# Two-layer hybrid decoder step in float32 on one core: block placement at the start, the engine that builds one tensor, and extra TensorE products

## What was changed

1. Every one of the 16 "ss" blocks gets a place: four in the ring, twelve in tensors that are unused so early. Their loads wait for no use. TensorE's order at the start changes with it, and the first two tiles of "u0" and "u1" are projected after block 11.
2. At the start VectorE copies the turned input to `xT` (ScalarE did), ScalarE squares it from PSUM, the higher powers of the scan's factor come after the second half of the norm.
3. Layer 1's `Gm` is built by VectorE, in four parts between its other work of layer 1; GpSimd's loop goes. TensorE's `kernels()` of layer 1 comes after the projection of "k", and "rope 3" and the `w_lo` of "k" stand inside the scan.
4. `stay_busy(bank, n)` issues n products of constants into a bank that nobody reads yet, ahead of waits of TensorE: at the start, ahead of the root of layer 1's norm, of the scan's output, of one set of probabilities and of "glu0".

```diff
-EARLY = (["ss0", "ss1", "u0", "u1"], ["u2", "u3", "u0", "u1"])
+EARLY = (["ss4", "ss5", "u0", "u1"] + [f"ss{m}" for m in range(6, 16)], ["u2", "u3", "u0", "u1"])
...
+        spare += [Toep[:, 0:8, :].rearrange("p g q -> p (g q)"), R1[:, 2560:2560 + D],
+                  pt[:, :, :].rearrange("p n x -> p (n x)"), scan[:, :, :].rearrange("p n x -> p (n x)")]
...
+            def stay_busy(bank, n, cols=512):
+                for _ in range(n):
+                    mm(bank[:, 0:cols], mean[:, :], (const if cols > P else mean)[:, 0:cols], True, True)
+            pe.wait_ge(mean_set, 1)
+            b = work.bank(0, "cT")
+            stay_busy(b, 16, P)
...
+            stay_busy(work.bank(0, "xT0"), 8, P)
             pe.wait_ge(x_in, 32)
...
+                    pe.wait_ge(*proj.room(l, "u0"))
+                    stay_busy(proj.bank(l, "u0"), 3)
                     spread_root(l)
+                    stay_busy(proj.bank(l, "u0"), 7)
                     project_two(l, ("u0", "u1"), range(KT), True)
...
+                pe.wait_ge(*work.room(l, "y0"))
+                stay_busy(work.bank(l, "y0"), 5)
                 pe.wait_ge(H_ready, (l + 1) * 2)
...
                         pe.wait_ge(*work.room(l, job))
+                        if (l, n) == (0, 2):
+                            stay_busy(work.bank(l, job), 8)
+                        pe.wait_ge(p_ready, l * 3 + (1 if n < 2 else 2))
...
+                    pe.wait_ge(*proj.room(l, f"glu{m}"))
+                    if m == 0:
+                        stay_busy(proj.bank(l, "glu0"), 4)
                     pe.wait_ge(hi_done, l * len(DENSE) + DENSE.index(unit) + 1)
...
-            def carriers(q):
+            def carriers(l, q):
+                if l and q == 0:
+                    dve.wait_ge(wb_ready, (l + 1) * 8)
+                    dve.wait_ge(*work.ready(l - 1, "y3"))
...
                     for m in range(4):
                         lo_part(l, m + 2)
+                        if m % 2:
+                            carriers(l, m // 2)
...
                     rope(m)
+                    if l and m == 0:
+                        carriers(l, 2)
...
+                else:
+                    carriers(l, 3)
                 step.add(v.memset(Hst[:, :, :, 0:1], 0.0))
...
                 own(cp(Hst[:, :, :, 4], four[:, :, :, 0]))
+                if l:
+                    rope(3)
+                    lo_part(l, 10)
...
-                for i0 in range(0, NI, 2):
-                    shape = [P, 2, T + 1, GC]
...
-                    step.add(tt(im, A(Asd[:, 1]), C(X), ALU.mult))
-                    step.add(tt(t, A(Ai), C(Y), ALU.mult))
-                    own(tt(t2, A(Ar), C(Cdif), ALU.mult))
-                    own(tt(re, im, t, ALU.add))
```

More of the change, by code:

```diff
@@ L100 @@
 SKEW_AT = ([None] * 2 + ["zs0"] * (T - 2),
-           ["za1", "za1", "za2", "za2", "za3", "za3", "zs0", "zs0"])
+           [None] * 2 + ["za2", "za2", "za3", "za3", "zs0", "zs0"])
 GATES_AT = (3, 5)
@@ L111, in ring_order @@
 def ring_order():
-    return ([(0, f"ss{m}") for m in range(2, 16)]
+    return ([(0, f"ss{m}") for m in range(RAW)]
             + [(l, unit) for l in range(DEPTH) for unit in DENSE if unit not in EARLY[l]])
@@ L162, in work_jobs @@
         jobs += [(l, x) for x in (("kcT0", "kcT1", "rope3", "rope4", "vT", "K0") if l == 0 else
-                                  ("kcT0", "kcT1", "K0", "rope3", "rope4", "vT"))]
+                                  ("kcT0", "kcT1", "rope3", "K0", "rope4", "vT"))]
         if ahead:
@@ L374, in build @@
                  R3[:, 0:D], R3[:, D:2 * D]]
+        spare += [Toep[:, 0:8, :].rearrange("p g q -> p (g q)"), R1[:, 2560:2560 + D],
+                  pt[:, :, :].rearrange("p n x -> p (n x)"), scan[:, :, :].rearrange("p n x -> p (n x)")]
+        for n in range(1, 4):
+            spare.append(Gm[:, :, :, :, :].rearrange("p r i t c -> p (r i t c)")[:, n * D:(n + 1) * D])
+        spare += [R2[:, 3 * D:4 * D], Upad[:, 0:D], u_sb[:, :, :, :].rearrange("p m t j -> p (m t j)")[:, 0:D]]
         fin = sb("fin", [P, 2, 1 + NB, NI])
@@ L487, in build @@
         ssm_ready = sem("ssm_ready")
-        sq_done, sq_added = sem("sq_done"), sem("sq_added")
+        sq_done, sq_added, sq_pairs = sem("sq_done"), sem("sq_added"), sem("sq_pairs")
         rstd_raw = sem("rstd_raw")
@@ L548, in caches @@
                 own = slice(l, l + 1)
-                for unit in EARLY[l][2:]:
+                for unit in EARLY[l][2:4]:
                     sp.wait_ge(used_of(l, unit), uses_at(l, unit))
@@ L563, in skew @@
                 if s == SKEW_AT[l].count(None):
-                    sp.wait_ge(zeros_set, 4)
+                    sp.wait_ge(zeros_set, 5)
                     sp.wait_ge(*work.taken(l, "K0"))
@@ L621, in _ @@
             sp.dma_start(crow[1:CT, :], a["c_sample"]).then_inc(cond_in, 16)
+            for m in range(2):
+                load(0, f"ss{m}")
             for name, r0, r1 in (("norm_g", R_G, R_BADA), ("b_ada", R_BADA, R_BGLU), ("b_glu", R_BGLU, R_D)):
@@ L630, in _ @@
             sp.dma_start(ldt, a["ssm_log_dt"].rearrange("l (i h) -> (l i) h", h=2)).then_inc(small_in, 16)
[L631 to L634, removed]
+            for m in range(2, 6):
+                load(0, f"ss{m}")
             for r, name in enumerate(("ssm_b_re", "ssm_b_im")):
@@ L637, in _ @@
                     .then_inc(b_in, 16)
-            for l, unit in UNITS[4:6]:
-                load(l, unit)
+            for m in range(6, 8):
+                load(0, f"ss{m}")
             sp.wait_ge(*work.ready(0, "cT"))
@@ L642, in _ @@
             load(0, "u1")
-            for l, unit in UNITS[6:14]:
+            for m in range(8, 16):
+                load(0, f"ss{m}")
+            for l, unit in UNITS[RAW:RAW + 2]:
                 load(l, unit)
@@ L654, in _ @@
                 sp.dma_start(sinkc, a["attn_sinks"].rearrange("l (v i) -> i (l v)", i=NQ)).then_inc(sinks_in, 16)
-            for own, unit in UNITS[14:]:
+            for own, unit in UNITS[RAW + 2:]:
                 load(own, unit)
@@ L683, in mm @@
                 return nc.tensor.matmul(out_, lhsT, rhs, start=start, stop=stop, skip_group_check=free)
+            def stay_busy(bank, n, cols=512):
[4 more added lines that the diff above has]
+            stay_busy(b, 16, P)
             pe.wait_ge(const_in, 16)
             pe.wait_ge(silu_r, 1)
-            b = work.bank(0, "cT")
             for k in range(KT):
@@ L732, in turn_sinks, with first_squares @@
                 mm(b[:, 0:DEPTH * KV], sel, sinkc, True, True).then_inc(sinks_turned, 1)
+            def first_squares():
+                pe.wait_ge(*work.room(0, "rms"))
+                pe.wait_ge(sq_added, KT - 1)
+                pe.wait_ge(sq_pairs, 2)
+                pe.wait_ge(mean_set, 3)
+                for rows, tile, t0 in ((slice(0, P), 0, 0), (slice(0, P), 1, P), (slice(0, NS), 2, SEQ),
+                                       (slice(NS, P), 2, SEQ)):
+                    o, toks = work.bank(0, "rms")[rows, tile:tile + 1], slice(t0, t0 + rows.stop - rows.start)
+                    mm(o, sqsum[:, toks], mean[:, 0:1], True, False)
+                    mm(o, xn(4)[:, toks], mean[:, 0:1], False, False)
+                    ins = mm(o, xn(6)[:, toks], mean[:, 0:1], False, True)
+                ins.then_inc(work.filled(0, "rms"), 1)
             def sum_squares(l, job, layers):
@@ L854, in _ @@
                     pe.wait_ge(*work.taken(0, "cT"))
-                    for m in range(4):
+                    for m in range(2):
                         modulation(0, f"ss{m}")
-                    sum_squares(0, "rms", 1)
+                    first_squares()
+                    turn_inputs_B()
+                    for m in range(2, 4):
+                        modulation(0, f"ss{m}")
+                    spread_root(0)
                     for m in range(4, 8):
@@ L860, in _ @@
                         if m == 5:
-                            spread_root(0)
                             turn_modulation(0, 0)
-                    turn_inputs_B()
                     turn_modulation(0, 1)
@@ L866, in _ @@
                         modulation(0, f"ss{m}")
-                    for m in range(12, 16):
+                    project_two(0, ("u0", "u1"), range(2), True)
+                    turn_modulation(0, 2)
+                    for m in range(12, 14):
                         modulation(0, f"ss{m}")
-                        if m == 13:
-                            turn_modulation(0, 2)
-                    project_two(0, ("u0", "u1"), range(2), True)
+                    project_two(0, ("u0", "u1"), range(2, 4), True)
+                    for m in range(14, 16):
+                        modulation(0, f"ss{m}")
                     turn_modulation(0, 3)
-                    project_two(0, ("u0", "u1"), range(2, 4), True)
                     project_two(0, ("u0", "u1"), range(4, KT), False)
@@ L938, in kernels @@
```

(88 more changed lines are left out.)

## What the kernel has to compute

```python
mod = silu(c) @ w_ada + b_ada                       # 9 conditioning rows, w_ada 1024 x 3072
shift, scale, gate = split(mod, 3)
h = rms_norm(x, norm_g) * (1.0 + scale) + shift
q, k, v, za, u, zs = split(h @ w_in)
ya = attention(rope(q), rope(k), v, sinks)          # window 128
ys, state = s5_branch(u, state, ...)                # complex diagonal scan, then y * sigmoid(y @ w_glu + b_glu)
x = x + gate * (concat([ya * silu(za), ys * silu(zs)]) @ w_out)
```

## Baseline

| | before |
|---|---|
| median of 2 runs | 416.55 us (412.89 and 420.21) |
| profiled execution's own time | 414.93 us |
| its span in the trace | 413.1 us |
| TensorE busy | 367.3 us (89%) |
| VectorE busy | 311.9 us (75%) |
| ScalarE busy | 202.1 us (49%) |
| GpSimd busy | 105.8 us (26%) |
| mean granted TensorE clock | 0.941 |
| DMA | 72.27 MB, mean 175 GB/s |

### Its profile

How to read it: one execution, slowest core, us unless ns; L and a number is a source line. 1 busy time by engine, 2 the same in 40 slices (tenths; PEclk the granted TensorE clock), 3 DMA queues, 4 the chain that set the end, 5 groups by cost and what they waited for, 6 DMA issues and landing times.

```text
span 413.1 us, 8248 instructions
## 1 busy us (share of the span) xinstructions
PE 367.3 (89%) x3114; PEld 316.1 (77%) x3114; DVE 311.9 (75%) x646; ACT 202.1 (49%) x431; POOL 105.8 (26%) x101
## 2 busy tenths in 40 slices
PE   2987799999997999569999769999977999999993
PEld 1441599799795979358989769999975989679992
DVE  2578499988999689998599864371689669985863
ACT  3754465354641175446335556347423067872432
POOL 4500000200002799980399800000000000001440
PEclk9978899999999999859999859999999899999997
DMA  8898889997399779122993071673996169631303
GB/s 245 255 345 296 209 195 339 188 199 237 91 271 219 236 198 320 51 64 57 304 323 72 8 234 51 131 119 128 219 172 180 17 142 338 162 101 52 102 2 127
DMA packets 125125, 72.27 MB, mean 175 GB/s; under 512 B 63385, under 2 KB 111605, under 8 KB 124990
## 3 DMA queue, kind: packets, MB, share of 16 engines
q1 hardware_dynamic: 112206, 65.55, 60.3%
q10 hardware_dynamic: 12880, 6.20, 6.4%
HBM read 64.74 MB, written 6.59 MB: 173 GB/s over the span
## 4 chain that ended last, share of the span: by engine, by line
PE 48%; DVE 27%; DMA 8%; ACT 6%; issue 5%; SPq 3%; ACTq 2%; DVEq 0%
PE bank L683 44%; DVE w_lo L1667 5%; DMA raw<-in_w_ada 3%; SPq L568 2%; PE bank L705 2%; DMA raw<-in_w_in 2%; DMA R<-in_x_sample 2%; ACT R L1432 2%; ACT w_hi L1251 2%; ACTq L1447 1%; DVE R L2052 1%; DVE scan L2047 1%; DVE sqsum L1614 1%; DMA R<-y_turn 1%; DVE R L1988 1%
## 5 line engine op out<-in xcount | busy, mean ns | idle before, releaser
L683 PE MATMUL bank<-h_hi,w_hi 128*128 128x320 f32 x448 | 139.3, 323 | 12.1 <-DVE h_lo L1863 5.5
L683 PE MATMUL bank<-h_lo,w_hi 128*128 128x320 f32 x448 | 135.2, 314 | 0.0
L683 PEld LDWEIGHTS bank<-h_hi,w_hi 128*128 128x128 f32 x448 | 86.2, 192 | 20.8 <-issue 10.4
L683 PEld LDWEIGHTS bank<-h_lo,w_hi 128*128 128x128 f32 x448 | 86.3, 193 | 0.2
L683 PE MATMUL bank<-h_hi,w_lo 128*128 128x320 f32 x448 | 82.5, 314 | 0.9 <-DVE w_lo L1667 0.9
L1667 DVE TENSOR_TENSOR w_lo<-raw,w_hi 128x1024 fp32r<-128x1024 f32 x50 | 64.2, 1286 | 18.3 <-ACT w_hi L1251 18.0
L683 PEld LDWEIGHTS bank<-h_hi,w_lo 128*128 128x128 f32 x448 | 71.3, 192 | 1.4 <-DVE w_lo L1667 1.4
L1251 ACT ACTIVATE w_hi<-raw 128x1024 fp32r<-128x1024 f32 x50 | 52.7, 1054 | 32.3 <-DMA raw<-in_w_in 18.3
L2273 POOL TENSOR_TENSOR ga<-xT,fing 128x320 f32<-128x320 f32 x4 | 6.5, 1632 | 148.2 <-DVE xT L2134 148.2
L683 PE MATMUL bank<-R,Gm 128*128 128x96 f32 x128 | 19.0, 315 | 5.5 <-DVE R L1988 5.5
L1432 ACT ACTIVATE R<-R,sm 128x128 f32<-128x128 f32 (+2 forms) x40 | 17.7, 443 | 11.2 <-DVE sm L2018 5.7
(11 more groups left out here) (309 smaller groups left out, 682.4 us busy)
## 6 DMA issues: line engine op xcount, KB each, us to landing
R<-in_w_ada SPq DMA_DIRECT2D x32, 512.0 KB, 6.5
raw<-in_w_in SPq DMA_DIRECT2D x32, 256.0 KB, 6.1
raw<-in_w_ada SPq DMA_DIRECT2D x14, 512.0 KB, 6.6
raw<-in_w_in SPq DMA_DIRECT2D x14, 512.0 KB, 5.7
raw<-in_w_out SPq DMA_DIRECT2D x32, 128.0 KB, 3.3
raw<-in_w_out SPq DMA_DIRECT2D x16, 256.0 KB, 3.3
R<-in_w_in SPq DMA_DIRECT2D x4, 512.0 KB, 6.9
raw<-in_w_glu SPq DMA_DIRECT2D x4, 512.0 KB, 4.7
```

The lines of the kernel that those rows point to most:

```text
L683: return nc.tensor.matmul(out_, lhsT, rhs, start=start, stop=stop, skip_group_check=free)
```

## Measured

Change in run time: +0.49%.

| | before | after |
|---|---|---|
| median | 415.5 us (42 runs) | 416.77 us (43 runs) |
| ratio after to before | | 1.0049, 95% interval 1.003 to 1.0068 |
| span of the profiled execution | 413.1 us | 414.2 us |
| TensorE busy | 367.3 us (89%) | 392.2 us (95%) |
| VectorE busy | 311.9 us | 316.1 us |

What follows compares the result with a forecast made beforehand. TensorE and VectorE were taken to bound the kernel in turns, the change acting where one waits for the other. Terms -4.5 - 6 - 3 - 1 + 1.5 = -13 us gave 403.5 us, range 396 to 412.

Steps and rivals of the forecast that it cites:

- case for slower: Whole kernel: layer 1's scan delayed by 3.7 us, no gain at the start, products outlasting waits by 6 us; about 425 us, slower 0.06.
- GpSimd slows VectorE in layer 0: Layer 0's gelu and softmax: an operation takes 973 ns while GpSimd builds Gm, 488 ns in layer 1; about 10 us over all groups.
- at most 11.9: Layer 0's gelu and softmax: the most time, in us, that could go, before the cost of twelve added products.
- three terms: Layer 0's gelu and softmax: TensorE's idle times of 4.29 and 3.37 us, and about 4 us for its slow clock.
- The price of an added product: Layer 0's twelve added products: 0.52 us each, from 1.04 us for eight of a quarter of the width; 6.2 us together.
- layer 0's stage (gelu and softmax): Layer 0's gelu and softmax: at most 11.9 us can go, twelve added products need 6.2 us; about 6 us less.
- That the products no longer hide once the wait is gone: Layer 0's gelu and softmax: the twelve added products' 6.2 us no longer hides once TensorE's wait is gone.
- The norm of layer 1: Norm of layer 1: the products fit into the waits (3.42 us), and the full clock gives about 3 us.
- The two scan outputs: Ahead of the two scan outputs: 1 us more comes off.
- The start: Start: last w_ada block lands some 8 us earlier; VectorE becomes the limit, with eight copies more; about 4.5 us less.
- VectorE's new work in layer 1: Layer 1: VectorE builds Gm in four parts of 3.7 us, three in idle time, the last before the scan; 1.5 us more.

## Afterwards

### Why the prediction was wrong: 403.5 us forecast, 416.77 us measured

The main cause: a gain of 16 us was there, and two other parts of the same change gave it back. Building layer 1's `Gm` on VectorE alone, with the order that goes with it, took the kernel from 415.1 to 399.29 us (ratio 0.9611, 0.9553 to 0.9669). Twelve added products of constants in layer 0 cost about 10 us of it: the change without these twelve took 407.39 us (ratio 0.9789, 0.9723 to 0.9856), with them 416.77 us (1.0049), which is 9.4 us by the medians and 10.8 us by the ratios. The new start costs 5 us alone (420.13 us, ratio 1.0122, 1.0079 to 1.0165), and 7 us by the difference between 406.18 us for the change without its wide products (ratio 0.9788, 0.9726 to 0.985) and 399.29 us for `Gm`'s move alone; the intervals allow both to be the same cost. In per cent of the kernel before, -3.9 for the move, +1.8 for the start and +2.6 for the products make +0.5, the measured change. That the parts cancel so nearly is chance. (The forecast's sum of -13 us is added up rightly; the terms of its case for slower make 426 us, where it said about 425.)

- **GpSimd slows VectorE in layer 0: right.** The prediction read from two groups (973 ns beside GpSimd, 488 ns without) that some 10 us of VectorE's time would go. The operation fell to 485 ns, and with `Gm` moved alone the stretch from layer 0's scan output to layer 1's norm fell from 102.8 to 92.1 us, 10.7 us where "at most 11.9" was said. (The forecast's own three terms, 4.29, 3.37 and about 4 us, make 11.7.)
- **The price of an added product: wrong, and this is the failed term of layer 0's stage (gelu and softmax), forecast -6 us.** It was estimated at 0.52 us, from eight 128-column products by the identity that took 1.04 us. Those are transposes. A 512-column float32 product took 0.86 us (eight in 6.87 us, two matmuls each). Twelve are 10.3 us, not 6.2, and the stage gained 2.9 us, not 6. The Trainium skill's page "FP8 and Floating Point Precision", section "TensorE Precision Notes", says that true FP32 takes four passes through the array. The trace agrees: passes of 320 columns start 0.147 us apart, which is 0.235 us for 512 columns, and 0.86 us is 3.7 times that, near four.
- **That the products no longer hide once the wait is gone: right, and it decided the outcome.** The move of `Gm` had the probabilities ready at 170.0 us, and the eight products began at 171.9 us. All 36 wide products put into the kernel before, where GpSimd still slows VectorE, left its time unchanged (416.75 us, ratio 1.003, 0.9985 to 1.0075). The prediction had the products keep the clock up, but there is nothing left for them to win here once VectorE is fast: without the twelve, "glu0" started after a wait of 0.79 us, with a granted clock of 1.00 from 170 to 200 us, and the stretch from layer 0's scan output to layer 1's norm took 90.6 us, against 99.9 us with them and 102.8 us before.
- **The norm of layer 1, forecast -3 us: wrong.** The step was "the products fit into the waits (3.42 us)". Even at the forecast's own 0.52 us the ten would take 5.2 us; they held TensorE for 10.0 us. The first three hold back the spread of the norm's root over the partitions, a job of TensorE, to 240.0 us though the root was ready at 237.1 us, and the projection began 13.2 us after the sums, against 9.0 us. The full clock behind them (1.00 in place of 0.57 from 240 to 250 us) returned some 2 us: from the sums to the second block of the projection it took 21.8 us, against 19.8 us before.
- **The two scan outputs, forecast -1 us: not borne out.** The five products ahead of each made the first group of the output faster (4.4 us in place of 6.1 us in layer 0, at full clock), but they outlasted the wait: the output began 1.5 us (layer 0) and 2.4 us (layer 1) after VectorE had delivered its input, before less than 0.1 us. Over the whole kernel the 24 wide products outside the twelve came out even: without the twelve the ratio was 0.9789, without all 36 it was 0.9788, each known to some 0.6 per cent.
- **The start, forecast -4.5 us: wrong in sign.** The step that failed is "the last block lands earlier, so VectorE's idle time goes". No wait for a block was left, but TensorE takes the last blocks in order behind projections that wait for VectorE, and the last row of modulations was turned at 45.80 us, before 45.69 us. VectorE's idle time moved forward: it waited 4.22 us for ScalarE's sines and began its powers at 27.8 us, before 23.6 us, and the higher powers now stand ahead of the last modulations. The granted clock from 20 to 30 us was 0.54 in the trace of the change and 0.50 to 0.56 in the others with the new start, against 0.83 in the kernel before, but 0.62 and 0.66 in the two others with the old start. Most of the loss lies ahead of layer 0's scan output: its input was ready at 128.8 to 131.2 us in the three traces with the old start and at 132.0 to 136.5 us in those with the new one. That the start as a whole costs 5 us is shown; which of its parts is not, and its 24 narrow products were not tried apart. Between the change without its wide products and `Gm`'s move alone, 5.4 us of the difference in the traces lie there and 3.0 us in layer 1 between norm and scan output; the cause of these 3.0 us stays open. Putting the turning of the scan's B inputs back to its old place gave 415.24 us (ratio 0.9983, 0.9944 to 1.0022, against 1.0049 for the change), about half a per cent, and the first low part of the normed input (`h_lo`) came no earlier.
- **VectorE's new work in layer 1, forecast +1.5 us: wrong.** With `Gm` moved alone, the stretch from layer 1's norm to its scan output fell by 4.7 us. The step that failed is "the last part stands before the scan". It does, but the order that came with the move took two waits from before the scan: VectorE had stood idle for 7.99 us for the product of "rope 3" and for 3.90 us for the `w_hi` of "k", and these now stand inside the scan, which began 51.0 us after the norm's sums in place of 59.9 us. That this order, and not the move itself, gives the 4.7 us is read from the traces; `kernels()` and the skews moved too, and no run tried them apart.

### What to carry to other kernels

An engine's idle time ahead of a wait is no free room if the same change makes that wait shorter: filler work should be sized from a trace of the kernel with the other parts in, and priced by a row of its own kind (a transpose is no price for a float32 product). A change of several parts that comes out even should be taken apart, since here one part was worth 3.9% and two others hid it. Loads that land earlier help only if the engine that uses them, in program order, is not waiting for something else.

### What the runs showed of the hardware that was not expected

VectorE's operations with both inputs in SBUF took longer while GpSimd worked, by 0.25 to 0.55 us each in most groups and not by a factor: the 320-column one of gelu twice as long (973 against 485 ns), the 2048-column one of the softmax a fifth longer (2728 against 2293 ns). So many short operations lose most. One with an input in PSUM did not change (`gs<-ez,bank` 475 ns beside GpSimd, 485 ns without). Two rows of before and one of after, from VectorE's groups between 143 and 180 us:

```profile
L2028 DVE TENSOR_TENSOR R<-R,sm 128x2048 f32<-128x2048 f32 x1 | 2.7, 2728 | 0.0
...
L1944 DVE SCALAR_TENSOR_TENSOR gs<-ez,bank 128x320 f32<-128x320 f32 x4 | 1.9, 475 | 0.0
```

```profile
L2096 DVE TENSOR_TENSOR R<-R,sm 128x2048 f32<-128x2048 f32 x1 | 2.3, 2293 | 0.0
```

The Trainium skill's page "SBUF — State Buffer", section "Who interferes with whom", states this rule: an instruction of VectorE with two SBUF inputs contends with one of GpSimd that reads SBUF, one with a single SBUF input outside the two-port modes does not. The trace agrees in both halves, except that one `TENSOR_SCALAR` with a single input in SBUF also took 606 ns beside GpSimd, against 171 ns without; whether it ran in a two-port mode the trace does not say.
